# The norm of a differential attention moved out of its loop into the stages behind it

**Profiler page.** The page is one execution under the profiler, slowest core; times in us unless marked ns, Lnnn a source line. Parts: engine busy times, 40 slices in busy tenths (PEclk is TensorE's granted clock), DMA queues, the critical chain, the costliest instruction groups (busy, mean ns, idle before and its releaser), DMA issues.

```text
span 1415.6 us, 19778 instructions
## 1 busy us (share of the span) xinstructions
PE 1275.7 (90%) x7731; PEld 1122.0 (79%) x7731; DVE 903.4 (64%) x1165; ACT 772.1 (55%) x1118; POOL 285.1 (20%) x236
## 2 busy tenths in 40 slices
PE   5896899899999998986967898999999999999895
PEld 3794566799889987984655697889989889889793
DVE  1448856453434345656575624889789799799776
ACT  3467664542323225324556424677777777777673
POOL 0367850200110012000003021012312303213113
PEclk9998998899999999996985896999999999999998
DMA  9842993243443254412921121699899899899882
GB/s 307 227 145 86 299 332 106 76 152 109 141 138 116 97 164 141 136 61 67 311 77 60 31 82 47 204 333 336 268 348 316 281 337 324 281 341 321 278 284 86
DMA packets 178362, 277.68 MB, mean 196 GB/s; under 512 B 7121, under 2 KB 105193, under 8 KB 178265
## 3 DMA queue, kind: packets, MB, share of 16 engines
q1 hardware_dynamic: 176040, 269.87, 57.6%
q0 software_dynamic: 2224, 6.49, 1.7%
HBM read 274.02 MB, written 2.31 MB: 195 GB/s over the span
## 4 chain that ended last, share of the span: by engine, by line
PE 70%; DVE 12%; issue 9%; ACT 5%; DMA 2%; POOL 1%; SPq 1%; DVEq 0%; ACTq 0%; POOLq 0%
PE psB L1963 5%; PE psB L1965 5%; PE psB L1964 5%; PE psB L1473 4%; PE psB L1475 4%; PE psB L1474 4%; PE psA L1963 3%; PE psA L1965 3%; PE psA L1964 3%; DVE Wl L2583 2%; PE psB L1703 2%; PE psB L1701 2%; PE psB L1702 2%; PE psA L1914 2%; PE psA L1473 2%
## 5 line engine op out<-in xcount | busy, mean ns | idle before, releaser
L2583 DVE TENSOR_TENSOR Wl<-raw,Wh 128x1408 fp32r<-128x1408 f32 (+2 forms) x144 | 247.2, 1740 | 58.1 <-ACT Wh L1373 57.1
L2026 DVE TENSOR_TENSOR Wl<-raw,Wh 128x2048 fp32r<-128x2048 f32 (+4 forms) x64 | 133.8, 2096 | 143.8 <-ACT Wh L1015 143.5
L1373 ACT CAST Wh<-raw 128x1408 fp32r<-128x1408 f32 (+2 forms) x144 | 196.9, 1374 | 27.6 <-PE psA L1965 14.4
L1015 ACT CAST Wh<-raw 128x2048 fp32r<-128x2048 f32 (+4 forms) x64 | 110.0, 1724 | 118.1 <-PE psB L1703 64.2
L1963 PE MATMUL psA<-Wh,hTh 128*128 128x352 f32 x360 | 118.3, 329 | 0.7 <-ACT hTl L1379 0.7
L1965 PE MATMUL psA<-Wh,hTl 128*128 128x352 f32 x360 | 116.6, 324 | 0.0
L1964 PE MATMUL psA<-Wl,hTh 128*128 128x352 f32 x360 | 116.0, 322 | 0.0
L920 POOL TENSOR_TENSOR yc<-yc,work 128x414 f32<-128x414 f32 x90 | 100.9, 1143 | 54.3 <-ACT work L1114 51.7
L1473 PE MATMUL psB<-Wh,hTh 128*128 128x256 f32 (+2 forms) x356 | 105.4, 296 | 7.0 <-DVE Wl L2026 2.5
L1474 PE MATMUL psB<-Wl,hTh 128*128 128x256 f32 (+2 forms) x356 | 104.7, 294 | 0.0
L1475 PE MATMUL psB<-Wh,hTl 128*128 128x256 f32 (+2 forms) x356 | 104.6, 294 | 0.0
(11 more groups left out here) (375 smaller groups left out, 3396.6 us busy)
## 6 DMA issues: line engine op xcount, KB each, us to landing
raw<-in_l_moe_w SPq DMA_DIRECT2D x108, 704.0 KB, 5.3
raw<-in_l_ada_w SPq DMA_DIRECT2D x48, 1024.0 KB, 5.8
raw<-in_l_ffn_w SPq DMA_DIRECT2D x28, 1024.0 KB, 5.3
raw<-in_l_moe_w SPq DMA_DIRECT2D x27, 768.0 KB, 6.3
gate_b<-in_l_moe_w SPq DMA_DIRECT2D x18, 768.0 KB, 6.9
gate_b<-in_l_moe_w SPq DMA_DIRECT2D x18, 704.0 KB, 5.7
raw_tail<-in_l_moe_w SPq DMA_DIRECT2D x18, 704.0 KB, 5.6
raw<-in_l_w_in SPq DMA_DIRECT2D x11, 1024.0 KB, 5.5
```

The source lines that it names most:

```text
L1015: act.copy(hi_of(u), raw_of(u)).then_inc(hi_ready, 1)
L1373: act.copy(half_of(Wh, h), raw_half(h)).then_inc(half_hi, 1)
L2026: dve.tensor_tensor(lo_of(u), raw_of(u), hi_of(u).bitcast(F32), ALU.subtract).then_inc(lo_ready, 1)
L2583: dve.tensor_tensor(half_of(Wl, h), raw_half(h), half_of(Wh, h).bitcast(F32), ALU.subtract).then_inc(half_lo, 1)
```

**Timings so far.**

| | before |
|---|---|
| median of three runs, us | 1414.78 (1412.36 to 1421.07) |
| span of the profiled execution, us | 1415.6 |
| TensorE busy | 1275.7 us (90%) |
| VectorE busy | 903.4 us (64%) |
| ScalarE busy | 772.1 us (55%) |
| GpSimd busy | 285.1 us (20%) |
| granted TensorE clock, mean | 0.935 |

**Computes.**

```python
o1 = attend(dq[:, :, :, 0:1], k_d[:, :, :, 0], v_d)
o2 = attend(dq[:, :, :, 1:2], k_d[:, :, :, 1], v_d)
od = rms_norm((o1 - lam * o2)[:, :, :, 0], sub_g) * (1.0 - LAMBDA_INIT)
om = attend(q[:, :, :, None], k_m, v_m)[:, :, :, 0]
o = concatenate([od, om], axis=-1) @ w_out
```

**Modification.** The differences are written undivided to six places of their own (two in `otok`, four in `zm`, whose contents have been used by then), and only their sums of squares are made in the differential attention. One root over all twelve sums is taken in the latent stage, and one reciprocal. GpSimd, behind its rotations, multiplies each difference by the reciprocal and by the gain, into which the factor 1 - LAMBDA_INIT is folded once. The three turns of the differential attention's tiles take place at steps 4, 7 and 10 of the latent attention.

```diff
@@ -55,6 +55,7 @@
 LATE_FROM = 6
 LAT_SPLIT = 23
 LAST_SPLITS = {12: 0, 18: 1}
+DIFF_AT = (4, 7, 10)
 OUT_SPLIT = 23
 AHEAD = S - 1
 
@@ -210,7 +211,6 @@
         yff = work[:, GS * TOK:GS * TOK + NT * DN].rearrange("p (b n) -> p b n", b=NT)
         zm = work[:, 0:NT * 416].rearrange("p (t n) -> p t n", t=NT)
         osb = work[:, 1248:1760]
-        od = work[:, 1760:2016]
         Pb = work[:, 2784:3552].rearrange("p (b n) -> p b n", b=2)
         otok = work[:, 3552:4064]
         ysil = work[:, 0:CT * TOK].rearrange("p (c n) -> p c n", c=CT)
@@ -352,10 +352,10 @@
                 takes("in1", b=24)
                 takes("latT", t=3)
                 takes("prep1", t=7)
-                takes("attend1", a=24, b=6, t=24 + NT)
+                takes("attend1", a=24, b=6, t=24)
                 takes("lat", b=14)
                 takes("prep2", t=14)
-                takes("attend2", a=24, b=3, t=24 + NT)
+                takes("attend2", a=24, b=3, t=24 + 2 * NT)
             takes(("out", l), **(dict(b=NT * YC) if l else dict(a=NT, b=NT)))
             takes(("norm", l, 1), t=KD)
             if l == 1:
@@ -404,6 +404,8 @@
         bias_ready = sem("bias_ready")
         pv_done = sem("pv_done")
         o_ready = sem("o_ready")
+        diff_scaled = sem("diff_scaled")
+        diff_ready = sem("diff_ready")
         x_added = sem("x_added")
         ln_in = sem("ln_in")
         ln_out = sem("ln_out")
@@ -516,10 +518,23 @@
             return 8 * t + 12
 
         def tgroup(a, s):
-            return first[f"attend{a}"]["T"] + s + sum(otile_at(t) <= s for t in range(NT - 1))
+            turned = sum(otile_at(t) <= s for t in range(NT - 1)) if a != 1 else 0
+            if a == 2:
+                turned += sum(at <= s for at in DIFF_AT)
+            return first[f"attend{a}"]["T"] + s + turned
+
+        def odiff(m):
+
+            if m < 2:
+                return otok[:, m * 256:(m + 1) * 256].rearrange("p (h d) -> p h d", h=2)
+            if m < 5:
+                return zm[:, m - 2, 0:256].rearrange("p (h d) -> p h d", h=2)
+            return zm[:, 0:2, 256:384]
 
         def otgroup(a, t):
-            f = first[f"attend{a}"]["T"]
+            if a == 1:
+                return first["attend2"]["T"] + DIFF_AT[t] + t
+            f = first[f"attend{a}"]["T"] + (NT if a == 2 else 0)
             return f + otile_at(t) + t if t < NT - 1 else f + 8 * NT + NT - 1
 
         def ckvT(h):
@@ -969,6 +984,15 @@
                 scale_link(pool.tensor_tensor(z, z, cos, ALU.mult))
                 pool.tensor_tensor(z, z, rot, ALU.add).then_inc(turned_in, 1)
                 pool.wait_ge(turned_in, n + 1)
+
+            pool.wait_ge(diff_scaled, 1)
+            for m in range(2 * NT):
+                o = odiff(m)
+                r = stats[:, 2 * m:2 * m + 2].unsqueeze(2).to_broadcast([P, 2, P])
+                gain = G["l1_diff_subln_g"].unsqueeze(1).to_broadcast([P, 2, P])
+                scale_link(pool.tensor_tensor(o, o, r, ALU.mult))
+                ins = pool.tensor_tensor(o, o, gain, ALU.mult)
+                ins.then_inc(diff_ready, 1)
             add(first["out", 1]["B"])
 
             pool.wait_ge(hT_lo, H["norm3"] + KD)
@@ -1162,16 +1186,14 @@
                         split_to(base["lat", 1] + 1)
                     if a == 2 and s in LAST_SPLITS:
                         split_to(base["out", 1] + LAST_SPLITS[s])
-                    if a == 1 and s % 4 == 1 and s > 4:
-                        square_root(stats[:, 12:14], stats[:, 10:12], 1.0 / P, eps_rms)
-                        table_of(ACT.Exp)
-                    if s in (otile_at(0), otile_at(1)):
+                    if a != 1 and s in (otile_at(0), otile_at(1)):
                         o_split(a, s // 8 - 1)
-                if a == 1:
-                    square_root(stats[:, 12:14], stats[:, 10:12], 1.0 / P, eps_rms)
+                    if a == 2 and s in DIFF_AT:
+                        o_split(1, DIFF_AT.index(s))
                 for k in range(NS - 2, NS):
                     asides_after(a, k)
-                o_split(a, NT - 1)
+                if a != 1:
+                    o_split(a, NT - 1)
 
             def ffn():
 
@@ -1326,6 +1348,8 @@
             for g in range(14):
                 j = g // NT if g < 2 * NT else 2 + (g - 2 * NT) // 4
                 step(base["lat", 1] + j)
+                if g == 3:
+                    square_root(stats[:, 144:156], stats[:, 0:12], 1.0 / P, eps_rms)
                 if g % 2:
                     b = first["lat"]["B"] + g
                     act.wait_ge(psB_full, b + 1)
@@ -1615,16 +1639,23 @@
                                              v, start=(k == 0), stop=(k == len(vs) - 1))
                         last.then_inc(pv_signal(a, s)[0], 1)
                         aside(a, s)
-                    if i in (otile_at(0), otile_at(1)):
+                    if a != 1 and i in (otile_at(0), otile_at(1)):
                         o_transpose(a, i // 8 - 1)
-                o_transpose(a, NT - 1)
+                    if a == 2 and i in DIFF_AT:
+                        o_transpose(1, DIFF_AT.index(i))
+                if a != 1:
+                    o_transpose(a, NT - 1)
 
             def o_transpose(a, t):
                 g = otgroup(a, t)
-                pe.wait_ge(o_ready, NT * a + t + 1)
+                if a == 1:
+                    pe.wait_ge(diff_ready, 2 * t + 2)
+                else:
+                    pe.wait_ge(o_ready, NT * (a // 2) + t + 1)
                 free_t(g)
                 for k in range(4):
-                    last = pe.transpose(psT[g % 2][:, k * P:(k + 1) * P], otok[:, k * P:(k + 1) * P], ident)
+                    src = odiff(2 * t + k // 2)[:, k % 2, :] if a == 1 else otok[:, k * P:(k + 1) * P]
+                    last = pe.transpose(psT[g % 2][:, k * P:(k + 1) * P], src, ident)
                 last.then_inc(psT_full, 1)
 
             def out_part(n, r, tiles=range(NT)):
@@ -2215,9 +2246,12 @@
                         gates_after(a, i - 2)
                     if i >= 2 and (i - 2) % per == per - 1:
                         rows_ready(a, (i - 2) // per)
-                    if i in (otile_at(0), otile_at(1)):
+                    if a != 1 and i in (otile_at(0), otile_at(1)):
                         o_low(a, i // 8 - 1)
-                o_low(a, NT - 1)
+                    if a == 2 and i in DIFF_AT:
+                        o_low(1, DIFF_AT.index(i))
+                if a != 1:
+                    o_low(a, NT - 1)
 
             def o_low(a, t):
                 k = otgroup(a, t)
@@ -2245,9 +2279,11 @@
                 link(dve.reciprocal(stats[:, 16:16 + per], stats[:, 64 + m * per:64 + (m + 1) * per]))
                 r = stats[:, 16:16 + per].unsqueeze(2).to_broadcast([P, per, n])
                 src = pv_bank(m)[:, :].rearrange("p (h d) -> p h d", h=per)
-                if NT * a + t >= 1 and (a != 1 or m % 2 == 0):
-                    pa, pt = divmod(NT * a + t - 1, NT)
-                    dve.wait_ge(psT_full, otgroup(pa, pt) + 1)
+                before = (a, t - 1) if t and a != 1 else (a - 1, (2 - a) * (NT - 1)) if a and m == 0 else None
+                if before is not None:
+                    dve.wait_ge(psT_full, otgroup(*before) + 1)
+                if a == 1 and m == 5:
+                    dve.wait_ge(state_out, 96)
                 if a != 1:
                     dve.tensor_tensor(otok.rearrange("p (h d) -> p h d", h=per), src, r, ALU.mult).then_inc(psB_free, 1)
                     dve.wait_ge(psB_free, g + 1)
@@ -2256,23 +2292,17 @@
                 o4 = osb.rearrange("p (h j d) -> p h j d", h=2, j=2)
                 dve.tensor_tensor(osb.rearrange("p (h d) -> p h d", h=per), src, r, ALU.mult).then_inc(psB_free, 1)
                 dve.wait_ge(psB_free, g + 1)
-                o2 = od.rearrange("p (h d) -> p h d", h=2)
+                o2 = odiff(m)
                 link(dve.scalar_tensor_tensor(out=o2, in0=o4[:, :, 1, :], scalar=stats[:, 92:93], in1=o4[:, :, 0, :],
                                               op0=ALU.mult, op1=ALU.add))
                 sq = scr[:, 0:256].rearrange("p (h d) -> p h d", h=2)
                 link(dve.tensor_tensor(sq, o2, o2, ALU.mult))
-                ask_root(dve.tensor_reduce(stats[:, 10:12], sq, AX.X, ALU.add))
-                link(dve.reciprocal(stats[:, 14:16], stats[:, 12:14]))
-                link(dve.scalar_tensor_tensor(out=o2, in0=o2, scalar=1.0 - LAMBDA_INIT,
-                                              in1=stats[:, 14:16].unsqueeze(2).to_broadcast([P, 2, P]),
-                                              op0=ALU.mult, op1=ALU.mult))
-                half = m % 2
-                ins = dve.tensor_tensor(otok[:, half * 256:(half + 1) * 256].rearrange("p (h d) -> p h d", h=2), o2,
-                                        G["l1_diff_subln_g"].unsqueeze(1).to_broadcast([P, 2, P]), ALU.mult)
-                if half == 1:
```

(13 more changed lines are left out.)

**Estimate beforehand.** The prediction took a chain through all engines as the bound, with TensorE mostly waiting for VectorE and ScalarE. It summed -5 (loop) - 5 (its end) + 5 (turns) = -5, and about 1 us for the clock: 1409 us, range 1400 to 1417.

**Effect.** The edit saved 0.66% of the run time.

| | before | after |
|---|---|---|
| median of six runs, us | 1419.36 (1412.36 to 1422.87) | 1410.01 (1405.98 to 1412.36) |
| ratio to before, 95% interval | | 0.9934 (0.9909 to 0.9959) |
| profiled execution: span, us | 1415.6 | 1408.5 |
| VectorE / ScalarE / GpSimd busy, us | 903.4 / 772.1 / 285.1 | 896.6 / 758.0 / 293.4 |
| TensorE busy, us | 1275.7 | 1280.5 |

A forecast was written before the change was run, and what follows sets the result against it.

The forecast's parts named there:

- The loop: Differential attention's loop: five of six roots leave, worth 7.5 us at most; TensorE's side products fill part, so 5 us gained.
- The end of the loop: End of differential attention: sixth root, last turn and TensorE's 4.7 us wait go, so the latent stage starts about 5 us earlier.
- A shorter slow clock at the start of the latent stage: Start of the latent stage: less time at the slow clock, about 1 us gained.
- GpSimd not waited for: GpSimd behind its rotations: about twelve more operations, about 10 us, first four due by the fifth latent score, should delay nothing.
- The turns: Latent attention: three turns come in, each a 1.9 us chain through TensorE, ScalarE and VectorE, with no slack: +5 us.

**Why the prediction was right in its time, and not in all its steps.**

The cause of the gain: the change takes two kinds of waits off TensorE. In the differential attention TensorE's busy time stayed as it was (61.80 and 61.87 us), and its idle time fell from 7.3 to 1.7 us; at the end of it, the wait for the last group's root, scaling and turn fell from 5.46 to 1.01 us. That is 10 us. Of it 6.9 us were given back in the latent attention, about 2.2 us to the three turns that moved there and about 4.7 us to TensorE's clock. In the profiled executions 3.9 us are left on the stretch that the change touches, while the medians of the runs differ by 9.4 us (ratio 0.9934).

- **The loop, forecast at -5 us: measured -5.5.** The forecast gave a third of TensorE's idle time away to side products; of 7.3 us 1.7 stayed idle. With the six roots put back alone the differential attention took 67.29 us against 63.60, so the roots are 3.7 us of it. With them eleven of ScalarE's table loads between exponential and root left this stretch, each 1283 ns in this trace; how much of the 3.7 us is theirs isn't separated from VectorE's wait for the root. The Trainium skill, page "ScalarE: Activation LUTs", section "What ACT_TABLE_LOAD costs", gives about 1283 ns for a load, the same for every set, and the trace agrees.
- **The end of the loop, forecast at -5 us: measured -4.5.** With the roots back, putting back TensorE's wait for the last of them made it 2.8 us longer again, of which the latent stage took back 0.7 us; so the stage doesn't hide it. The kernel took 2.4 us longer by the medians and 3.3 us by the ratios, with intervals that overlap.
- **A shorter slow clock at the start of the latent stage, forecast at -1 us: measured -0.8 for the stage, but the step did not hold.** The first products took 0.33 us each, where they had taken 0.52 behind the long wait; but 15 us into the stage the clock fell for 20.5 us, where it had fallen for 17.1, and the stage's granted clock is 0.74 before and after. Where the 0.8 us come from isn't shown.
- **GpSimd not waited for: right.** Its twelve operations took 8.3 us (forecast: about 10), from 745.12 to 753.47 us, and the first turn, which needs four of them, began at 755.18 us.
- **The turns, forecast at +5 us from 1.9 us of chain each: this term failed.** With the three turns left out, the latent attention took 55.44 us in place of 57.58, at nearly the same granted clock (0.68 and 0.71); with five unread products in both kernels it took 47.38 us without the turns and 49.62 with them, at 0.88 in both. So all three cost 2.1 to 2.2 us, 0.7 each. The chain's 1.9 us is the time from one end of a turn to the other. TensorE went on sooner: it started the next scores 0.85 us after the start of the first turn, at the lower clock, and 0.44 us after the start of the third, at 2.4 GHz.
- **The clock in the latent attention was not in the sum: about +4.7 us**, the 6.9 us that this attention lost less the 2.2 of the turns. Behind step 12, where ScalarE and VectorE split the output projection's first weights, the time rose by 6.7 us; ahead of it the clock rose sooner than in the kernel before and hid the turns (17.25 us and 17.08). In the changed kernel the clock rose to 2.4 GHz ahead of step 12, TensorE then waited 0.65, 1.34 and 1.27 us, and from 778.64 to 799.12 us it ran at 1.2 GHz with hardly a gap. Five products that nothing reads, put into these waits, took that stretch away: 33.11 us behind step 12 in place of 40.33, and the kernel at 1402.55 us (ratio 0.9873). In all four profiled executions of the changed kernel without these products (as it is, without the turns, with the roots back, with roots and wait back) the clock fell so, at 779 to 782 us, and with them it did not. The Trainium skill, page "TensorE: Matmul & The Clock Gate", section "A second HAM failure mode: psum-queue depth-cycling", tells of a kernel in which small idle times between groups of products make the clock move between its two levels; this trace agrees, with no single wait above 1.34 us between the rise and the fall; in the kernel before the clock stayed up through waits of 0.36 and 1.26 us at the split.

So the total came out near by luck: two errors in the latent attention stood against each other, the turns some 3 us too dear and the clock's 4.7 us missing. It also came out on a base that moved: the forecast was 5.8 us below the median known then, and the measured fall is 9.4 us.

Two things stay open. First, the profiled stretch explains 3.9 us, and the medians differ by 9.4. The spans of the two profiled executions differ by 7.1 us: 1.4 us of it lie ahead of the stretch, where two executions of the kernel before differ by 2.9 us among themselves, and 1.8 us behind it, where the same work saw a granted clock of 0.96 in place of 0.95. The profiled executions of the kernel before, which agree on the stretch (165.36 and 165.39 us), may also be better than most: their mean granted clock is 0.935 and 0.938, where thirty other runs of that kernel have 0.923 to 0.934, and the second took 1414.67 us, some 4 us below the median of its kernel. So the kernel before may mostly lose more to the lower clock than its profile shows; in which stretch isn't shown. With the clock held up behind the split by unread products in both kernels, the change is worth 11.1 us on the stretch (162.67 to 151.57) and 12.4 us of medians; of the 11.1, 2.4 us are the latent stage, which had a clock of 0.82 in that execution of the changed kernel and of 0.73 in that of the kernel before.

Second, it isn't shown why the clock rose early. In the kernel before it rose some 22 us into the latent attention in both executions, with two waits of some 0.4 and 1.3 us at the split still to come, and did not fall at them; in the changed kernel it rose after some 13 us, and in its four variants (unread products, no turns, roots back, roots and wait back) after 10 to 13. But the kernel before with the unread products rose at some 12 us as well, ahead of the first of them, with the same work up to there.

**What to carry to other kernels.**

A reduction whose result is wanted only later should not be finished inside a loop that runs through all engines: keep the raw sums, finish them all at once where the function's table is loaded anyway, and hand the scaling to an engine that is idle. Read the worth of that from the idle time of the engine that has the most work in the loop (7.3 us here, 5.5 won), and the price of what is moved from what it holds up at its new place, not from its own length. After such a move, look at the granted clock of the stages behind it: what was won by taking waits away (10 us) can in part go to a stretch at half clock (7.2 us), and a few unread products in the right waits may bring it back.

**What the runs showed of the hardware.**

- TensorE's clock fell from 2.4 to 1.2 GHz without one long wait: from 768.8 to 778.5 us it was busy for 6.6 of 9.7 us, with no wait above 1.34 us, and the lower level then lasted 20.5 us although TensorE was busy for 20.43 of them.
- The same work on the same data, up to there, saw the clock rise some 22 us into a stage in two executions and some 12 us into it in another, worth 2.6 us.
- GpSimd's multiplies of 128x256 took 0.61 to 0.73 us each behind the rotations; among the rotations, operations of that size took up to 1.50 us.
